# Layer 0 attention: V products of two key heads in one bank, the sink as a score column, scaling per head

## The edit

- Two main units (key heads g and g+1 of the same queries) are multiplied with V together: block by block, one head into rows 0 to 63 of bank 6 and the other into rows 64 to 127. Two context units of successive triples are paired in the same way. The products move to other places in the steps (`todo`, `lead`), and 12 buffers instead of 5 hold the turned blocks.
- The result of a pair leaves the bank in one copy of 128 rows (ScalarE) and one subtraction (VectorE): 16 of each instead of 24.
- GpSimd writes the sink behind the scores as column nb*128 (rows of 641 elements instead of 640), so maximum, exponential and sum take it in; the separate operations on the sink on VectorE and ScalarE go.
- VectorE takes the reciprocal of the sum and scales head by head, as each exponential arrives.

```diff
-    S4 = [alloc(st2, [P, 4, 640], name="s4") for _ in range(3)]
-    PT = [alloc(st2, [P, 512], name="pt") for _ in range(3)] + [SG[:, 0, :], SG[:, 1, :]]
-    NSM = alloc(st2, [P, 3, 4, 8], name="nsm")
+    S4 = [alloc(st2, [P, 4, 641], name="s4") for _ in range(3)]
+    PT = [alloc(st2, [P, 512], name="pt") for _ in range(10)] + [SG[:, 0, :], SG[:, 1, :]]
+    NSM = alloc(st2, [P, 3, 4, 4], name="nsm")
...
+    def att_pt(n, j):
+        m, kind = n // 3, n % 3
+        if kind == 0:
+            return PT[j]
+        if kind == 1 or m % 2:
+            return PT[5 + j]
+        return PT[10 + j]
+
+    def att_pt_read(n, j):
+        m, kind = n // 3, n % 3
+        if kind == 2:
+            return [("main", m, j)] if m % 2 else [("ctx", m - 1, j)] if m > 1 else []
+        done = [("main", m - 1, j)] if m > 0 and j < len(AUNITS[n - 3][2]) else []
+        if kind == 1 and m > 0 and m % 2 == 0 and j < 2:
+            done = [("ctx", m - 1, j)]
+        return done
+
+    def att_pair(n):
+        m, kind = n // 3, n % 3
+        return (3 * m, 3 * m + 1) if kind < 2 else (3 * m - 1, 3 * m + 2)
+
+    def att_ended(n):
+        m, kind = n // 3, n % 3
+        if kind == 2:
+            return [("main", m)] if m >= 0 else []
+        return [("ctx", m - 1)] if kind == 0 and m > 0 and m % 2 == 0 else []
...
+        def turn(n, j):
+            t = TBASE[n] + j
+            if t > 1:
+                e.wait_ge(*at_ac.at("pt", t - 2))
+            for i in range(4):
+                if j == 0:
+                    e.wait_ge(*at_dv.at("prob", n, i))
+                x = e.transpose(B[4 + t % 2][:, i * P:i * P + P], S4[n % 3][:, i, j * P:j * P + P], ID)
+            x.then_inc(*at_mm.up("tr", t))
+            if j == len(AUNITS[n][2]) - 1:
+                at_mm.also("s4", n)
+
+        def values(kind, m, j):
+            pair = att_pair(3 * m if kind == "main" else 3 * m + 2)
+            blocks = AUNITS[pair[1]][2]
+            if j == 0 and (kind, m) != ("main", 0):
+                e.wait_ge(*(at_dv.at("ol", "main", m) if kind == "ctx" else
+                            at_dv.at("ol", "ctx", m - 1) if m % 2 == 0 else at_dv.at("ol", "main", m - 1)))
+            for n in pair:
+                g = AUNITS[n][0]
+                e.wait_ge(*at_ac.at("pt", TBASE[n] + j))
+                x = e.matmul(B[6][HALF[g % 2], :], VT[:, blocks[j], 64 * g:64 * g + 64], att_pt(n, j)[:, :],
+                             start=j == 0, stop=j == len(blocks) - 1)
+            x.then_inc(*at_mm.up(kind, m, j))
+            if j == len(blocks) - 1:
+                at_mm.also("o", kind, m)
+
         def out(n):
-            g, q0, blocks, nw, mask = AUNITS[n]
-            rows = slice(64 * (g % 2), 64 * (g % 2) + 64)
-            nb = len(blocks)
-            for j in range(nb + 2):
+            m, kind, nb = n // 3, n % 3, len(AUNITS[n][2]) if n < NAU else 0
+            last = len(AUNITS[3 * m][2]) if n < NAU else 0
+            todo = {0: [("ctx", m - 1, j) for j in range(2)] if m > 0 and m % 2 == 0 else [],
+                    1: [("main", m, j) for j in range(2)],
+                    2: [("main", m, j) for j in range(2, last)]}[kind]
+            lead = {0: 2, 1: 3, 2: 1}[kind]
+            for j in range(max(nb, lead + len(todo))):
                 if j < nb:
-                    t = TBASE[n] + j
-                    if t > 1:
-                        e.wait_ge(*at_ac.at("pt", t - 2))
-                    for i in range(4):
-                        if j == 0:
-                            e.wait_ge(*at_dv.at("prob", n, i))
-                        x = e.transpose(B[4 + t % 2][:, i * P:i * P + P], S4[n % 3][:, i, j * P:j * P + P], ID)
-                    x.then_inc(*at_mm.up("tr", t))
-                    if j == nb - 1:
-                        at_mm.also("s4", n)
+                    turn(n, j)
                 if j == 1 and n + 2 in ASTEP:
                     ada_mm(e, ASTEP[n + 2])
-                if j == 2 and n > 0:
-                    e.wait_ge(*at_dv.at("ol", n - 1))
-                if j > 1:
-                    e.wait_ge(*at_ac.at("pt", TBASE[n] + j - 2))
-                    x = e.matmul(B[6][rows, :], VT[:, blocks[j - 2], 64 * g:64 * g + 64], PT[j - 2][:, :],
-                                 start=j == 2, stop=j == nb + 1)
-            x.then_inc(*at_mm.up("o", n))
+                if 0 <= j - lead < len(todo):
+                    values(*todo[j - lead])
...
-            e.activation(s[:, i, 0:nb * P], s[:, i, 0:nb * P], ACT.Exp, bias=sm[:, i, 1:2],
+            e.activation(s[:, i, 0:nb * P + 1], s[:, i, 0:nb * P + 1], ACT.Exp, bias=sm[:, i, 1:2],
                          accum_out=sm[:, i, 2:3]).then_inc(*at_ac.up("exp", n, i))
-            if i == 3:
-                e.wait_ge(*at_dv.at("es", n))
-                e.activation(sm[:, :, 3], sm[:, :, 3], ACT.Exp).then_inc(*at_ac.up("es", n))
 
         def turned(n, j):
             if j < len(AUNITS[n][2]):
                 t = TBASE[n] + j
                 e.wait_ge(*at_mm.at("tr", t))
-                if n > 0:
-                    e.wait_ge(*at_mm.at("o", n - 1))
-                e.activation(PT[j][:, :], B[4 + t % 2][:, :], ACT.Copy).then_inc(*at_ac.up("pt", t))
-
-        def high(n):
-            g, q0 = AUNITS[n][0], AUNITS[n][1]
-            rows = HALF[g % 2]
-            e.wait_ge(*at_mm.at("o", n))
-            e.activation(OH[rows, 4 * (g // 2):4 * (g // 2) + 4, q0:q0 + P],
-                         B[6][rows, :].rearrange("p (a b) -> p a b", a=4), ACT.Copy).then_inc(*at_ac.up("oh", n))
+                for done in att_pt_read(n, j):
+                    e.wait_ge(*at_mm.at(*done))
+                e.activation(att_pt(n, j)[:, :], B[4 + t % 2][:, :], ACT.Copy).then_inc(*at_ac.up("pt", t))
+
+        def high(kind, m):
+            g, q0 = AUNITS[3 * m + 2 * (kind == "ctx")][0:2]
+            e.wait_ge(*at_mm.at("o", kind, m))
+            e.activation(OH[:, 4 * (g // 2):4 * (g // 2) + 4, q0:q0 + P],
+                         B[6][:, :].rearrange("p (a b) -> p a b", a=4), ACT.Copy).then_inc(*at_ac.up("oh", kind, m))
...
+        def sink(n):
+            sk = VCOLS["sink"][0] + 4 * AUNITS[n][0]
+            e.tensor_copy(S4[n % 3][:, :, len(AUNITS[n][2]) * P], VEC[:, sk:sk + 4]).then_inc(*at_po.up("sink", n))
+
...
-            e.tensor_reduce(sm[:, :, 0], s[:, :, 0:nb * P], AX.X, MAX).then_inc(*at_dv.up("max", n))
-            sk = VCOLS["sink"][0] + 4 * g
+            e.wait_ge(*at_po.at("sink", n))
+            e.tensor_reduce(sm[:, :, 0], s[:, :, 0:nb * P + 1], AX.X, MAX).then_inc(*at_dv.up("max", n))
             e.wait_ge(*at_dv.at("max", n))
-            e.tensor_tensor(sm[:, :, 1], sm[:, :, 0], VEC[:, sk:sk + 4], MAX).then_inc(*at_dv.up("smax", n))
-            e.wait_ge(*at_dv.at("smax", n))
-            e.tensor_scalar(sm[:, :, 1], sm[:, :, 1], -1.0, None, MUL).then_inc(*at_dv.up("neg", n))
+            e.tensor_scalar(sm[:, :, 1], sm[:, :, 0], -1.0, None, MUL).then_inc(*at_dv.up("neg", n))
 
         def soft(n):
-            g, nb, s, sm = AUNITS[n][0], len(AUNITS[n][2]), S4[n % 3], NSM[:, n % 3, :, :]
-            sk = VCOLS["sink"][0] + 4 * g
-            e.wait_ge(*at_dv.at("neg", n))
-            e.tensor_tensor(sm[:, :, 3], sm[:, :, 1], VEC[:, sk:sk + 4], ADD).then_inc(*at_dv.up("es", n))
-            e.wait_ge(*at_ac.at("es", n))
-            e.tensor_tensor(sm[:, :, 2], sm[:, :, 2], sm[:, :, 3], ADD).then_inc(*at_dv.up("den", n))
-            e.wait_ge(*at_dv.at("den", n))
-            e.reciprocal(sm[:, :, 2], sm[:, :, 2]).then_inc(*at_dv.up("rden", n))
-            e.wait_ge(*at_dv.at("rden", n))
+            nb, s, sm = len(AUNITS[n][2]), S4[n % 3], NSM[:, n % 3, :, :]
             for i in range(4):
-                e.tensor_scalar(s[:, i, 0:nb * P], s[:, i, 0:nb * P], sm[:, i, 2:3], None,
+                e.wait_ge(*at_ac.at("exp", n, i))
+                e.reciprocal(sm[:, i, 3:4], sm[:, i, 2:3]).then_inc(*at_dv.up("rden", n, i))
+                e.wait_ge(*at_dv.at("rden", n, i))
+                e.tensor_scalar(s[:, i, 0:nb * P], s[:, i, 0:nb * P], sm[:, i, 3:4], None,
                                 MUL).then_inc(*at_dv.up("prob", n, i))
 
-        def out(n):
-            g, q0, blocks, nw, mask = AUNITS[n]
-            rows = HALF[g % 2]
+        def low(kind, m):
+            g, q0 = AUNITS[3 * m + 2 * (kind == "ctx")][0:2]
             heads = slice(4 * (g // 2), 4 * (g // 2) + 4)
-            e.wait_ge(*at_ac.at("oh", n))
-            e.tensor_tensor(OL[rows, heads, q0:q0 + P], B[6][rows, :].rearrange("p (a b) -> p a b", a=4),
-                            OH[rows, heads, q0:q0 + P].bitcast(F32), SUB).then_inc(*at_dv.up("ol", n))
+            e.wait_ge(*at_ac.at("oh", kind, m))
+            e.tensor_tensor(OL[:, heads, q0:q0 + P], B[6][:, :].rearrange("p (a b) -> p a b", a=4),
+                            OH[:, heads, q0:q0 + P].bitcast(F32), SUB).then_inc(*at_dv.up("ol", kind, m))
...
```

(61 more changed lines are left out.)

## The computation

```python
s_win = jnp.einsum('bnqhgd,bnkhd->bnhgqk', qb, kw).astype(F32) * scale
s_ctx = jnp.einsum('bnqhgd,blhd->bnhgql', qb, kc).astype(F32) * scale
...
s_win = jnp.where(mask[None, :, None, None], s_win, NEG_INF)
sinks = jnp.broadcast_to(sink_logit, s_win.shape[:-1] + (1,))
p = jax.nn.softmax(jnp.concatenate([s_win, s_ctx, sinks], axis=-1), axis=-1)
p_win = p[..., :3 * BLOCK].astype(v.dtype)
p_ctx = p[..., 3 * BLOCK:3 * BLOCK + L].astype(v.dtype)
o = jnp.einsum('bnhgqk,bnkhd->bnqhgd', p_win, vw) + jnp.einsum('bnhgql,blhd->bnqhgd', p_ctx, vc)
...
s_cc = jnp.einsum('blhgd,bmhd->bhglm', qcg, kc).astype(F32) * scale
pc = jax.nn.softmax(jnp.concatenate([s_cc, sinks_c], axis=-1), axis=-1)[..., :L].astype(vc.dtype)
yc = jnp.einsum('bhglm,bmhd->blhgd', pc, vc).reshape(B, L, D_MODEL) @ w_o
```

## Where the time went without the edit

| what | value |
|---|---|
| time, median of 3 runs | 3834.51 us (3832.03 to 3839.9) |
| the profiled execution | 3835.58 us, span 3833.8 us |
| TensorE busy, whole span | 3480.1 us (91%) |
| VectorE, ScalarE, GpSimd busy, whole span | 2060.8, 1504.4, 220.4 us |
| chain that ended last, by engine | PE 80%, DVE 8%, ACT 6%, issue 3% |
| 200 to 442 us: TensorE, VectorE, ScalarE, GpSimd busy | 214.13, 158.57, 179.72, 28.04 us |
| 200 to 442 us: granted TensorE clock | 0.97 |
| 200 to 442 us, share of DMA | 0.20 |

### Profiler output for the unedited kernel

How to read it: one execution, slowest core, us unless ns; L and a number is a source line. 1 busy time by engine, 2 the same in 40 slices (tenths; PEclk the granted TensorE clock), 3 DMA queues, 4 the chain that set the end, 5 groups by cost and what they waited for, 6 DMA issues and landing times.

```text
span 3833.8 us, 59821 instructions
## 1 busy us (share of the span) xinstructions
PE 3480.1 (91%) x24660; PEld 2741.9 (72%) x24660; DVE 2060.8 (54%) x3400; ACT 1504.4 (39%) x2750; POOL 220.4 (6%) x431
## 2 busy tenths in 40 slices
PE   6888999999989976777899999789999989799998
PEld 4754678888866766766578887566888666568886
DVE  4366553344466755774544455755444655454446
ACT  4467542222244632332533333424333533343334
POOL 0011000000000004333300000000000000000000
PEclk8999999999999987999999999879999999899999
DMA  4111223331124777774222231111222211122221
GB/s 190 43 67 67 77 77 121 143 138 60 64 81 131 183 195 161 174 178 128 101 87 99 99 110 66 47 50 66 95 94 98 75 67 55 39 77 88 99 99 55
DMA packets 294413, 378.22 MB, mean 99 GB/s; under 512 B 240448, under 2 KB 243392, under 8 KB 259584
## 3 DMA queue, kind: packets, MB, share of 16 engines
q1 hardware_dynamic: 280912, 328.78, 26.9%
q10 hardware_dynamic: 13232, 45.61, 3.6%
HBM read 330.30 MB, written 44.06 MB: 98 GB/s over the span
## 4 chain that ended last, share of the span: by engine, by line
PE 80%; DVE 8%; ACT 6%; issue 3%; DMA 2%; POOL 0%; SPq 0%; ACTq 0%; DVEq 0%; POOLq 0%
PE ps L257 19%; PE ps L258 18%; PE ps L259 18%; PE ps L777 2%; PE ps L1324 1%; PE ps L1326 1%; PE ps L1325 1%; PE ps L339 1%; DVE wlo L249 1%; PE ps L767 1%; PE ps L2151 1%; PE ps L2845 1%; PE ps L2179 1%; PE ps L2169 1%; PE ps L3833 1%
## 5 line engine op out<-in xcount | busy, mean ns | idle before, releaser
L242 ACT ACTIVATE whi<-panel 128x512 fp32r<-128x512 f32 (+1 forms) x517 | 435.2, 842 | 587.5 <-PE ps L259 573.0
L249 DVE TENSOR_TENSOR wlo<-panel,whi 128x512 fp32r<-128x512 f32 (+1 forms) x517 | 495.8, 960 | 237.2 <-ACT whi L242 228.3
L257 PE MATMUL ps<-dh,whi 128*128 128x512 f32 (+1 forms) x1280 | 474.2, 370 | 0.0
L258 PE MATMUL ps<-dh,wlo 128*128 128x512 f32 (+1 forms) x1280 | 471.3, 368 | 0.0
L259 PE MATMUL ps<-dl,whi 128*128 128x512 f32 (+1 forms) x1280 | 471.0, 368 | 0.0
L257 PE MATMUL ps<-xh,whi 128*128 128x512 f32 x1088 | 441.8, 406 | 26.9 <-DVE xl L2886 20.8
L258 PE MATMUL ps<-xh,wlo 128*128 128x512 f32 x1088 | 428.2, 394 | 0.0
L259 PE MATMUL ps<-xl,whi 128*128 128x512 f32 x1088 | 427.8, 393 | 0.0
L257 PE MATMUL ps<-hh,whi 128*128 128x512 f32 (+1 forms) x960 | 352.4, 367 | 26.4 <-DVE hl L460 26.3
L258 PE MATMUL ps<-hh,wlo 128*128 128x512 f32 (+1 forms) x960 | 339.9, 354 | 0.0
L259 PE MATMUL ps<-hl,whi 128*128 128x512 f32 (+1 forms) x960 | 339.4, 354 | 0.0
(11 more groups left out here) (540 smaller groups left out, 5824.6 us busy)
## 6 DMA issues: line engine op xcount, KB each, us to landing
panel<-in_w SPq DMA_DIRECT2D x246, 1024.0 KB, 4.8
late<-s_fe ACTq DMA_DIRECT2D x16, 1024.0 KB, 5.9
late<-s_fe ACTq DMA_DIRECT2D x48, 256.0 KB, 3.6
s_fe<-x SPq DMA_DIRECT2D x24, 256.0 KB, 3.2
late<-s_fe ACTq DMA_DIRECT2D x8, 768.0 KB, 5.5
s_fe<-xx SPq DMA_DIRECT2D x16, 256.0 KB, 2.7
s_fe<-ctx SPq DMA_DIRECT2D x24, 128.0 KB, 2.8
s_ia<-panel SPq DMA_DIRECT2D x24, 128.0 KB, 4.6
```

The lines of the kernel that those rows point to most:

```text
L242: e.activation(unit(u)[0][:, 0:kc, :], w, ACT.Copy).then_inc(*w_hi.up(u))
L249: e.tensor_tensor(lo[:, 0:kc, :], w, hi[:, 0:kc, :].bitcast(F32), SUB).then_inc(*w_lo.up(u))
L257: e.matmul(out, hi[:, k, :], xh, start=k == 0, stop=False)
L258: e.matmul(out, lo[:, k, :], xh, start=False, stop=False)
```

## A guess before measuring

The prediction took TensorE (busy 214 of about 240 us) to bound the attention stage, ScalarE (180 us) close behind. Periods falling from 31.5 to 28.4 us, eight times, give 25 us: 3834.5 - 25 = 3809.5 us; predicted 3809 us, range 3794 to 3825.

## Measured

New time over old: 0.9876, so faster.

| | before | after |
|---|---|---|
| time, median (lowest to highest) | 3835.84 us (3832.03 to 3839.9) | 3788.93 us (3781.79 to 3794.09) |
| ratio, 95% interval | | 0.9876 (0.9856 to 0.9897) |
| the profiled execution, span | 3835.58, 3833.8 us | 3791.59, 3789.8 us |
| first score product to last V product | 200.7 to 439.5 us | 200.3 to 397.5 us |

The change brings 47 us by the medians; the two profiled executions differ by 44.0 us, and 41.6 us of that (238.8 to 197.2 us) lie in the attention stage itself. The 3394 us behind 440 us of the old trace and the 3392 us behind 398 us of the new one are the same work at the same granted clock (0.96 in both).

The account below looks back on a forecast made before the run.

Parts of the forecast that it names:

- The main cause, as forecast: V products in the attention stage: the two heads of a pair, in different column halves, overlap, halving about 76 us.
- The saving: TensorE in the attention stage: pairing the halves of the 176 V products takes off 38 us of work.
- The step that failed: Attention stage: a three-unit period falls from 31.5 to about 28.4 us, paced by ScalarE and VectorE; eight periods give 25 us.
- ScalarE's 46.5 us of waiting for scores: Attention stage: this wait should shrink as the V products ahead of the scores move to other places; no size given.
- 13 of the 38 us freed on TensorE: Attention stage: not all 38 us come back, since TensorE and ScalarE hand over each block; 25 us was forecast.
- eight equal periods of 31.5 us: Attention stage: one three-unit period, 273.08 to 304.62 us, was taken for all eight, giving 25 us in total.
- Paced by ScalarE and VectorE: Attention stage after the change: these two engines set the three-unit period of about 28.4 us.
- The softmax: Attention stage: ScalarE loses 24 small exponentials (4.9 us); VectorE loses 72 small operations, gains 72 reciprocals, about even.
- A miscount: ScalarE's copies of results out of the bank: 8 of 24 evictions go, about 4.7 us.
- The way to the other side: Attention stage: VectorE becomes the pace, the period grows by 1.5 us, giving 3846 us; slower had chance 0.04.

## Looking back

### Why the direction was forecast rightly and the size too small

Forecast was 25 us, 3809 us, with a range of 3794 to 3825 us; measured were 47 us, 3788.9 us, outside the range.

**The main cause, as forecast: products of two key heads in the two halves of the columns run at the same time.** Twelve V instructions take 2.80 us in the changed kernel and 5.36 us when both heads write into one half, all else alike, and that one edit costs 32 of the 47 us (3820.9 against 3788.9 us, 30 us by the ratios). The reading behind it was right: sixteen modulation instructions of 32 columns took 1.07 us where one takes 0.38 us. The saving was sized right too: 76 us of V products should have become 38, and their busy time, which also counts the end of the last one of each group, fell from 89.8 to 52.6 us, by 37 us.

**The step that failed: "A three-unit period of 31.5 us should fall to about 28.4 us by my estimate, paced by ScalarE and VectorE."** The period fell to 24.7 us. ScalarE's work in it was sized nearly right: about 170 us in the stage are 21.3 us for each of eight periods, 21.8 us were measured. The error is in the idle time left beside that work: 28.4 us would have left ScalarE 6.6 us of idle time in a period, hardly less than the 8.0 us it had; measured are 3.0 us. The forecast itself had named ScalarE's 46.5 us of waiting for scores as what should shrink, because the V products that stand ahead of the scores move to other places, but its sum has no term for it. The wait fell to 19.0 us; those 27.5 us are 3.4 us a period, nearly all of the 3.7 us that the forecast missed.

The forecast gave back 13 of the 38 us freed on TensorE because TensorE and ScalarE hand each other every block and TensorE already waited 10.6 us for copies ahead of V products. These waits did not grow: 10.6 us ahead of V products and 10.3 us ahead of transposes before, 18.7 us in all after. The V products now stand in places where their blocks have long been copied (TensorE's waits have no such line for them any more), and twelve instructions in a row (2.80 us) fill the step of the context unit, which has only two blocks to turn. With the pairs alone, sink and scaling as before, the kernel already took 3801.8 us, 34 us less than before, though in that trace the stage itself was only 26.3 us shorter.

The forecast also took eight equal periods of 31.5 us. Only the four whose main units have five key blocks last about that long (30.6 to 31.5 us); those with four took 26.7 to 27.7 us. Over seven periods from end to end the gain was 6.0 us for each, against the 3.1 us forecast, so this did not make the error.

**"Paced by ScalarE and VectorE" was half right.** VectorE, 20.2 us busy in a 24.7 us period, does not set the pace: 14.8 us more work on it cost 2 to 4 us, and nothing in a period at the full granted clock (22.31 us in both kernels). ScalarE does: 15 us of further copies cost 20 us, the other 5 us within the uncertainty, and in a period at the full granted clock 1.7 us more work made it 1.7 us longer. But TensorE does as well, which the forecast left out. It is busy for 22.15 us of the 24.7 us period, more than ScalarE with 21.78 us. Added transposes, which stand ahead of a wait for a copy, cost 6 us for 15 us put in; the V products in one half, 31 us more work, cost 30 to 32 us. The Trainium skill says in TensorEngine Tiling (Array Packing), section Performance Considerations, that tiling speeds up TensorE but not the evacuation of its banks, and that after a fourfold speedup this copying may become the bottleneck. The runs here, with a twofold one, agree in part: copying sets the pace beside TensorE, not in its place.

**The softmax was sized at nothing.** The forecast counted its operations (ScalarE less 24 small exponentials, 4.9 us; VectorE about even) and no wait. Alone it brings 7 us by the medians, though only 2.2 us in the trace of the stage; behind the pairs it brings 13 us (15.3 us in the stage). In one period at the full granted clock it is 0.1 us alone (31.41 to 31.28 us) and 1.6 us behind the pairs (26.35 to 24.74 us). With the pairs alone, VectorE waited 43.6 us for the exponential of the sink, scaled four heads at once, and came late to the next scores; for their eviction TensorE waited 13.8 us, against 1.9 us in the kernel before. In the changed kernel, where each head is scaled as its exponential arrives, VectorE's corresponding wait is 11.3 us and TensorE's 4.0 us. The sink column and the scaling head by head were not tried apart, so which of them brings more is open.

**A miscount:** 12 evictions of results go, not 8: 4 pairs of context units and 8 of main units leave 12 of 24. At 0.6 us each that is 2.4 us more off ScalarE. Its busy time fell by 12.6 us over the stage (176.5 to 163.9 us), where the forecast had 9.6 us.

**The way to the other side did not happen.** It had VectorE become the pace through per-head reciprocals and rows of 641 elements. The reciprocals take 0.16 us each, and VectorE's busy time over the stage fell, from 155.1 to 148.9 us; the scaling of 640 elements takes 555 ns in rows of 641, and took 548 ns in rows of 640.

### What to carry to other kernels

Where two engines hand blocks to each other and both are busy (here 88% and 75% of a period), look at what each idle stretch waits for before giving back a part of the freed time: here it was the work that the change takes away, and the idle time went with it. After the change, no engine's busy time alone gave the period (22.15 and 21.78 us of 24.7 us). Adding work to each engine in turn shows what it costs at the place where it is put and not for the engine as a whole: TensorE's added transposes fell into a wait, its longer V products did not. Compare periods with the same granted clock before the times of the whole. A result that is gathered before anything is passed on (four heads and a sink) cost little here while TensorE had more to do, and more once that was gone.

### What the runs showed of the hardware

- Two float32 products of 64 columns in the two halves of one bank start 0.01 us apart (311.34 and 311.35 us), though the program has the whole product of one head ahead of the other's and each is two instructions; the second ones start together as well (311.82 and 311.83 us). Twelve instructions take 2.80 us, against 5.36 us in one half: 1.91 times.
- Between transposes of all 128 columns the gain is as full: the two V instructions that the kernel before has for a block took 1.07 us, the four of a pair in the changed kernel take 1.08 us, in this row of its timeline:

```profile
321.34 1.08 PE L803 MATMUL ps<-pt,v 128*64 128x512 f32 x4
```

- Copying 128 rows of a bank out costs ScalarE hardly more than 64 rows: 613 ns against 589 ns.
- In the kernel with more work for VectorE, two periods with five key blocks and a granted clock of 0.94 (a part of them at 1.2 GHz) took 26.34 and 26.33 us; the same two at 1.00 took 24.74 and 24.73 us in the changed kernel, and the one between them, at 1.00 in both, 24.31 and 24.30 us.
